# Second feed-forward product of a hybrid decoder step: the sample tokens' matmuls spread over four column groups of the array

## The chip, the cores and the metric

The kernel runs on the eight cores of one Trainium2 chip. Every core runs the same program on its own share of the tokens, and the cores do not talk to each other. The metric is the device time of one execution in microseconds, taken from the slowest core. A core has a matrix engine (PE, with its weight loads shown apart as PEld), a vector engine (DVE), a scalar engine (ACT), a general-purpose engine (POOL) and a queue engine (SP). PE writes its results into PSUM, which has eight banks of 128 partitions by 512 float32 numbers.

## What is computed

One layer of a decoder on 8192 prompt tokens and 128 sample tokens, with a model width of 2048. The part that matters here is the end of the layer:

```
x1 = layer_norm(DEEPNORM_ALPHA * x + mix, ln1_g, ln1_b)
ff = jnp.einsum('btf,fd->btd', jnp.square(jax.nn.relu(jnp.einsum('btd,df->btf', x1, w_ff1))), w_ff2)
pe = jnp.einsum('btp,pd->btd', p, w_pe) * jax.nn.sigmoid(jnp.einsum('btd,de->bte', x1, w_pe_gate))
x2 = layer_norm(DEEPNORM_ALPHA * x1 + ff + pe, ln2_g, ln2_b)
```

`w_ff1` is 2048 x 8192 and `w_ff2` is 8192 x 2048. Each core has 1024 prompt tokens and 16 sample tokens, 1040 in all; both kinds go through the same weights.

## The kernel before

**Tiles.** The tokens of a core form nine token tiles: tiles 0 to 7 with 128 prompt tokens each, and tile 8 with the 16 sample tokens. After the first half of the layer (projections, the two recurrent head groups, output projection, first layer norm), `X1` holds the residual in float32 with tokens on partitions, and `X1T` its transpose in bfloat16. The gate product (L960 and L962, eight column blocks of 256) adds the `pe` term into `X1`.

**Feed-forward.** The 8192 hidden columns are worked off in eight slices (`fs`) of eight blocks of 128 (`fl`). In a slice the first product (L984) makes, for each `fl`, the hidden values of 512, 512 and 16 tokens, sixteen matmuls each, with the weights as the stationary operand; ACT takes the ReLU (L988), DVE squares it into `HT` (L989). Then comes the second product (L1002): for each of four blocks of 512 output columns (`cb`) and each token tile, eight matmuls with the tile's hidden values as the stationary operand (128 x 128, or 128 x 16 for tile 8) and 512 columns of `w_ff2` as the moving one, summed in one PSUM bank. DVE adds the bank to `X1` (L1006), for tile 8 on 16 partitions. So tile 8 takes eight matmuls of 512 columns in each of the 32 pairs of slice and column block, as many as a full tile.

**The last slice** is cut in two: token tiles 0 to 5 for all four column blocks, then tiles 6 to 8 for all four, with the `w_ff2` blocks loaded a second time. Behind it stands the second layer norm, tile by tile: statistics on DVE (L892, four instructions a tile, and L895), the inverse deviation on ACT (L896, L897), a shift on DVE (L898), scale and shift of the 128 x 2048 tile on ACT (L899), the multiply by the gain on DVE (L900), the addition of the bias on POOL (L901), and the store from SP (L73).

**Order.** A list scheduler in the kernel (`schedule`) orders each engine's instructions from a table of costs, and semaphores join the engines. An operation names what it reads and writes, and PSUM banks are such names: the next user of a bank waits until the last one has been read. `bank()` hands out five banks in turn to all products; two more (`PB`) serve bfloat16 transposes and one (`PSX`) a sum in the first half. The weights come by DMAs issued on POOL, in order, into four buffers `W1` and three buffers `WB`; a DMA waits on POOL until PE has finished with the buffer. `SIG` is one buffer between ACT and DVE.

Of the kernel before, what the change touches and what calls it, by code (L numbers as in the profile page):

```python
# [5 lines left out]
F32 = mybir.dt.float32  # L6
BF16 = mybir.dt.bfloat16
AF = mybir.ActivationFunctionType
ALU = mybir.AluOpType
# [242 lines left out]
def build_program(dbg=False):  # L252
# [29 lines left out]
    P = Prog(nc)  # L282
    AR = Arena(nc, 206 * 1024)
    PS = [nc.alloc_psum_tensor("ps%d" % i, [128, 512], F32) for i in range(5)]
    PSX = nc.alloc_psum_tensor("psx", [128, 512], F32)
    PB = [nc.alloc_psum_tensor("pb%d" % i, [128, 1024], BF16) for i in range(2)]
    st = dict(ps=0, pb=0, ev=0, wr=0)

    def bank():
        i = st["ps"]; st["ps"] = (i + 1) % 5  # L290
        return PS[i], "PS%d" % i
# [259 lines left out]
    for hh in range(8):  # L551
# [10 lines left out]
        for tt in range(8):  # L562
            ps, pk = proj_tm(Wv, wvk, tt, 128)
# [6 lines left out]
        for j in range(2):  # L570
            ps, pk = bank()

            def acc(e, ps=ps, j=j):
                for c in range(8):
# [4 lines left out]
                 r=[pk, "C"], w=["SINIT%d_%d" % (hh, j)])  # L579
# [370 lines left out]
    for cb in range(8):  # L950
        s = cb % 3
# [19 lines left out]
    w1_v = w_ff1.rearrange("(dt p) f -> p dt f", p=128)  # L971
    w2_v = w_ff2.rearrange("(ft p) c -> p ft c", p=128)
    w1i = 0
    for fs in range(8):
        for fl in range(8):
            ft = fs * 8 + fl
            s = w1i % 4; w1i += 1
            P.dma("pool", W1[s][:], w1_v[:, :, ft * 128:(ft + 1) * 128], w=["W1_%d" % s], sem="W1_%d" % s, cost=5.5)
            for t0, n in ((0, 512), (512, 512), (1024, 16)):
                ps, pk = bank()  # L980

                def mm(e, ps=ps, s=s, t0=t0, n=n):
                    for dt in range(16):
                        ins = e.matmul(ps[:, 0:n], W1[s][:, dt, :], X1T[:, dt, t0:t0 + n], start=(dt == 0), stop=(dt == 15))  # L984
                    return ins
                tiles = range(t0 // 128, (t0 + n - 1) // 128 + 1)
                P.op("pe", mm, r=["W1_%d" % s] + [k for tt in tiles for k in x1t_keys(tt)], w=[pk], cost=0.3 + 16 * n / 2400.0)
                P.op("act", lambda e, ps=ps, n=n: e.activation(SIG[:, 0:n], ps[:, 0:n], AF.Relu), r=[pk], w=["SIG", "SIG2"])  # L988
                P.op("dve", lambda e, fl=fl, t0=t0, n=n: e.tensor_tensor(HT[:, fl, t0:t0 + n], SIG[:, 0:n], SIG[:, 0:n], ALU.mult), r=["SIG", "SIG2"], w=["HT%d_%d" % (fl, t0)])  # L989
        groups = [list(range(9))] if fs < 7 else [[0, 1, 2, 3, 4, 5], [6, 7, 8]]  # L990
        for gi, grp in enumerate(groups):
            for cb in range(4):
                s = (fs * 4 + cb + 2 + gi) % 3
                P.dma("pool", WB[s][:], w2_v[:, fs * 8:(fs + 1) * 8, cb * 512:(cb + 1) * 512], w=["WB%d" % s], sem="WB%d" % s, cost=9.0)
                for tt in grp:
                    np_ = 128 if tt < 8 else 16
                    t0k = (tt // 4) * 512 if tt < 8 else 1024
                    ps, pk = bank()

                    def mm(e, ps=ps, tt=tt, np_=np_, s=s):  # L1000
                        for fl in range(8):
                            ins = e.matmul(ps[0:np_, :], HT[:, fl, tt * 128:tt * 128 + np_], WB[s][:, fl, :], start=(fl == 0), stop=(fl == 7))  # L1002
                        return ins
                    P.op("pe", mm, r=["WB%d" % s] + ["HT%d_%d" % (fl, t0k) for fl in range(8)], w=[pk], cost=2.0)
                    dst = X1[0:np_, tt, cb * 512:(cb + 1) * 512]
                    P.op("dve", lambda e, dst=dst, ps=ps, np_=np_: e.tensor_tensor(dst, dst, ps[0:np_, :], ALU.add), r=[pk, "X1_%d" % tt], w=["X1_%d" % tt])  # L1006
# [94 lines left out]
```

How the kernel before makes its waits and increments, by code:

```python
        def run(eng_name, e):  # L172
            seen = {}
            for i in order[eng_name]:
                op = ops[i]
                need = {}
                for d in op["deps"]:
                    p = ops[d]
                    if p["dma_sem"] is not None:
                        key, val = ("d", p["dma_sem"]), p["target"]
                    else:
                        key, val = ("e", p["eng"]), p["ms"]
                    if val > need.get(key, 0):
                        need[key] = val
                for key, val in need.items():
                    if seen.get(key, 0) >= val:
                        continue
                    sm = dsem[key[1]] if key[0] == "d" else esem[key[1]]
                    e.wait_ge(sm, val)
                    stats["waits"] += 1
                    seen[key] = val
                ins = op["fn"](e)
                if op["dma_sem"] is not None:
                    ins.then_inc(dsem[op["dma_sem"]], 16)
                elif op["has_dep"]:
                    ins.then_inc(esem[op["eng"]], 1)
            if eng_name == "sp":
                for k, c in self.dma_sem_count.items():
                    if seen.get(("d", k), 0) < 16 * c:
                        e.wait_ge(dsem[k], 16 * c)
```

## Time and profile before

| | us |
|---|---|
| median of three runs | 2936.91 |
| the three runs | 2871.92, 3161.9, 2936.91 |
| span of the profiled execution, slowest core | 2863.8 |
| lowest run less that span | 8.1 |

The span runs from the first to the last instruction of a core. The time of the profiled execution itself is not listed apart; the lowest of the runs lies 8.1 us above its span, which is taken for what lies around a span. In the profile, a row names the line of the kernel, the engine, the operation and the tile it writes and reads (`arena` is any buffer on chip, `ps` a PSUM bank); "128*16 128x512" is a matmul with a stationary operand of 128 rows by 16 columns and a moving operand of 512 columns.

### The profile page before, as it was taken

Reading aid. Unit: us, or ns where it says so; the run is one execution under the profiler, and the core shown is the slowest. Engines: PE = TensorE matmul, PEld = TensorE weight load, DVE = VectorE, ACT = ScalarE, POOL = GpSimd, SP = SyncE. Lnnn points to the kernel's source line nnn. Section 1 sums busy time; section 2 is a strip of 40 time slices with the busy share of each in tenths; the row PEclk is TensorE's granted clock in tenths of the full one; section 3 lists DMA queues with packets and bytes.
Section 4 is the critical chain, followed back from the end, with each engine's and each line's share of the span. In section 5 each row is a group of like instructions: output and inputs, shape, how many; then the busy total and the mean of one; then the engine's idle time right before and its main releaser. Section 6 shows DMA issues by size and latency. Waiting matters only on the chain.

```text
span 2863.8 us, 42398 instructions; the slowest of 8 cores (2827.2 to 2863.8 us)
## 1 busy us (share of the span) xinstructions
PE 2355.7 (82%) x14978; PEld 1323.8 (46%) x15148; DVE 1011.2 (35%) x2325; ACT 531.2 (19%) x1265; POOL 456.2 (16%) x430
## 2 busy tenths in 40 slices
PE   0799928887797887868649659999999999999993
PEld 0567716453463534435214447744444444444441
DVE  0422115444434435352611911222323233232337
ACT  0111111322324323232400411110010100101013
POOL 1121012122021000000000533311010110101007
PEclk9999958797797777868569879999999999999996
DMA  7466283655636655452394093466565755646644
GB/s 89 71 68 67 30 115 60 140 70 139 123 72 151 118 86 106 81 110 43 97 208 74 1 140 51 63 66 75 67 73 69 72 69 65 76 65 66 78 55 149
DMA packets 376721, 244.72 MB, mean 85 GB/s; under 512 B 142434, under 2 KB 370930, under 8 KB 373794
## 3 DMA queue, kind: packets, MB, share of 16 engines
q0 software_dynamic: 299408, 148.59, 43.8%
q1 hardware_dynamic: 77106, 93.40, 11.3%
q8 instruction: 126, 2.06, 0.3%
q14 instruction: 81, 0.66, 0.1%
HBM read 346.30 MB, written 44.24 MB: 136 GB/s over the span
## 4 chain that ended last, share of the span: by engine, by line
PE 73%; DMA 14%; DVE 5%; issue 4%; ACT 2%; POOL 1%; POOLq 0%; SPq 0%; DVEq 0%; ACTq 0%
PE ps L1002 17%; PE ps L984 16%; PE ps L469 13%; PE ps L433 12%; PE ps L871 4%; PE ps L960 4%; DMA C_s<-arena 2%; DMA arena<-x_pre 2%; DMA arena<-x_own 2%; DMA arena<-st_ret 2%; DMA retS_s<-arena 1%; DMA arena<-w_out 1%; PE psx L723 1%; DVE arena L716 1%; DMA arena<-w_pe_gate 1%
## 5 line engine op out<-in xcount | busy, mean ns | idle before, releaser
L1002 PE MATMUL ps<-arena 128*128 128x512 bf16 (+1 forms) x2256 | 500.9, 379 | 3.7 <-issue 1.3
L984 PE MATMUL ps<-arena 128*128 128x512 bf16 (+1 forms) x3015 | 466.0, 308 | 3.3 <-issue 0.2
L433 PE MATMUL ps<-arena 128*128 128x512 bf16 (+1 forms) x1995 | 368.2, 337 | 14.3 <-DVE arena L446 4.3
L469 PE MATMUL ps<-arena 128*128 128x256 bf16 (+1 forms) x3328 | 369.8, 273 | 0.0
L1002 PEld LDWEIGHTS ps<-arena 128*128 128x128 bf16 (+1 forms) x2304 | 218.1, 97 | 282.6 <-issue 24.3
L469 PEld LDWEIGHTS ps<-arena 128*128 128x128 bf16 (+1 forms) x3328 | 321.8, 97 | 42.9 <-issue 1.9
L984 PEld LDWEIGHTS ps<-arena 128*128 128x128 bf16 x3072 | 226.5, 97 | 245.4 <-issue 3.8
L1006 DVE TENSOR_TENSOR arena<-arena,ps 128x512 f32<-128x512 f32 (+1 forms) x288 | 197.1, 686 | 283.7 <-PE ps L1002 283.7
L433 PEld LDWEIGHTS ps<-arena 128*128 128x128 bf16 x2048 | 166.1, 100 | 198.6 <-issue 44.0
L73 POOL DMA_DIRECT2D arena<-w_ff x100 | 104.8, 1050 | 866.6 <-PE ps L1002 483.3
L988 ACT ACTIVATE arena<-ps 128x512 f32<-128x512 f32 (+1 forms) x192 | 88.2, 459 | 815.6 <-PE ps L984 744.5
L989 DVE TENSOR_TENSOR arena<-arena 128x512 bf16<-128x512 f32 (+1 forms) x192 | 99.8, 520 | 363.1 <-ACT arena L988 363.1
L960 PE MATMUL ps<-arena 128*128 128x256 bf16 (+1 forms) x1152 | 139.3, 275 | 27.6 <-DMA arena<-w_pe_gate 19.3
L871 PE MATMUL ps<-arena 128*128 128x512 bf16 (+1 forms) x564 | 125.6, 382 | 33.0 <-DMA arena<-w_out 32.4
L309 DVE CAST arena<-ps 128x256 bf16<-128x256 f32 (+2 forms) x116 | 50.3, 433 | 288.8 <-PE ps L469 256.1
L421 PE MATMUL ps<-arena 128*128 128x128 bf16 (+1 forms) x272 | 30.2, 299 | 145.8 <-DMA arena<-x_pre 85.2
L960 PEld LDWEIGHTS ps<-arena 128*128 128x128 bf16 (+1 forms) x1152 | 110.6, 98 | 46.8 <-issue 32.6
L629 POOL TENSOR_TENSOR arena<-arena 128x256 bf16<-128x256 f32 (+1 forms) x72 | 48.4, 672 | 490.4 <-DVE arena L628 190.6
L711 PE MATMUL ps<-arena 16*128 16x256 bf16 x256 | 67.4, 379 | 71.2 <-DVE arena L716 44.1
L716 DVE SCALAR_TENSOR_TENSOR arena<-arena,ps 128x512 f32<-128x512 f32 x128 | 90.7, 712 | 98.9 <-DMA arena<-st_ret 58.1
L73 POOL DMA_DIRECT2D arena<-w_in x49 | 57.3, 1175 | 386.5 <-PE ps L469 175.6
L901 POOL TENSOR_TENSOR arena<-arena 128x2048 f32<-128x2048 f32 (+1 forms) x18 | 96.2, 5356 | 76.1 <-DVE arena L898 49.0
(192 smaller groups left out, 1931.9 us busy)
## 6 DMA issues: line engine op xcount, KB each, us to landing
arena<-w_in POOLq DMA_DIRECT2D x48, 1024.0 KB, 12.1
arena<-w_ff POOLq DMA_DIRECT2D x36, 1024.0 KB, 9.3
arena<-w_ff POOLq DMA_DIRECT2D x64, 512.0 KB, 7.8
arena<-st_ret SPq DMA_DIRECT2D x64, 256.0 KB, 3.4
retS_s<-arena SPq DMA_DIRECT2D x64, 256.0 KB
arena<-st_C SPq DMA_DIRECT2D x64, 256.0 KB, 2.9
C_s<-arena SPq DMA_DIRECT2D x64, 256.0 KB
arena<-x_own SPq DMA_DIRECT2D x4, 2048.0 KB, 11.4
```

The source lines that it names most:

```text
L73: return self._add(eng, lambda e: e.dma_start(out=out, in_=in_), r, w, dma_sem=sem, cost=cost)
L433: ins = e.matmul(ps[:, 0:n], W[:, dt, ct * 128:(ct + 1) * 128], XT[:, dt, t0:t0 + n], start=(dt == 0), stop=(dt == 15))
L469: ins = e.matmul(ps[0:np_, 0:ncols], XT[:, dt, tt * 128:tt * 128 + np_], W[:, dt, 0:ncols], start=(dt == 0), stop=(dt == 15))
L716: P.op("dve", lambda e: e.scalar_tensor_tensor(flat, flat, scal, pst[:, 0:512], ALU.mult, ALU.add), r=[pks, "SST%d" % sl, "IWB"], w=["SST% ...
L871: ins = e.matmul(ps[0:np_, :], ACT_T[:, kt, tt * 128:tt * 128 + np_], ring[s][:, kt, :], start=(kt == 0), stop=(kt == nk - 1))
L901: P.op("pool", lambda e: e.tensor_tensor(xv, xv, LNB[0:np_, :], ALU.add), r=[xk, "LNB"], w=[xk], cost=4.0)
L960: e.matmul(ps[0:np_, 0:256], X1T[:, dt, tt * 128:tt * 128 + np_], Wb[:, dt, :], start=(dt == 0), stop=(dt == 15))
L984: ins = e.matmul(ps[:, 0:n], W1[s][:, dt, :], X1T[:, dt, t0:t0 + n], start=(dt == 0), stop=(dt == 15))
L988: P.op("act", lambda e, ps=ps, n=n: e.activation(SIG[:, 0:n], ps[:, 0:n], AF.Relu), r=[pk], w=["SIG", "SIG2"])
L989: P.op("dve", lambda e, fl=fl, t0=t0, n=n: e.tensor_tensor(HT[:, fl, t0:t0 + n], SIG[:, 0:n], SIG[:, 0:n], ALU.mult), r=["SIG", "SIG2"], w ...
L1002: ins = e.matmul(ps[0:np_, :], HT[:, fl, tt * 128:tt * 128 + np_], WB[s][:, fl, :], start=(fl == 0), stop=(fl == 7))
L1006: P.op("dve", lambda e, dst=dst, ps=ps, np_=np_: e.tensor_tensor(dst, dst, ps[0:np_, :], ALU.add), r=[pk, "X1_%d" % tt], w=["X1_%d" % tt])
```

## The change

Tile 8 leaves the loop of full tiles. It gets four banks of its own, one for each column block, which stay open over all eight slices. The eight matmuls of a pair of slice and column block are dealt out to four column groups of the array: `fl` 0 and 4 to columns 0 to 31 (output partitions 0 to 15), 1 and 5 to columns 32 to 63 (partitions 32 to 47), and so on. DVE reads these banks in the last slice alone, with four additions of 16 partitions for each column block. All other products of the feed-forward part share the remaining four banks. In every slice tile 8 stands first in the list of tiles, and in the last slice it belongs to the first of the two parts.

```diff
+    FB = [(PS[0][:], "PS0"), (PS[1][:], "PS1"), (PS[2][:], "PS2"), (PB[1][:].bitcast(F32), "PB1")]
+    SB = [(PS[3][:], "PS3"), (PS[4][:], "PS4"), (PSX[:], "PSX"), (PB[0][:].bitcast(F32), "PB0")]
...
-                ps, pk = bank()
+                ps, pk = fbank()
...
-        groups = [list(range(9))] if fs < 7 else [[0, 1, 2, 3, 4, 5], [6, 7, 8]]
+        groups = [[8, 0, 1, 2, 3, 4, 5, 6, 7]] if fs < 7 else [[8, 0, 1, 2, 3, 4, 5], [6, 7]]
...
-                    np_ = 128 if tt < 8 else 16
-                    t0k = (tt // 4) * 512 if tt < 8 else 1024
-                    ps, pk = bank()
+                    if tt == 8:
+                        sb, sk = SB[cb]
+
+                        def smm(e, sb=sb, s=s, fs=fs):
+                            for fl in range(8):
+                                g = fl % 4
+                                ins = e.matmul(sb[32 * g:32 * g + 16, :], HT[:, fl, 1024:1040], WB[s][:, fl, :],
+                                               start=(fs == 0 and fl < 4), stop=(fs == 7 and fl >= 4), tile_position=(0, 32 * g))
+                            return ins
+                        P.op("pe", smm, r=["WB%d" % s] + ["HT%d_1024" % fl for fl in range(8)], w=[sk], cost=0.6)
+                        if fs == 7:
+                            dst = X1[0:16, 8, cb * 512:(cb + 1) * 512]
+                            for g in range(4):
+                                P.op("dve", lambda e, dst=dst, sb=sb, g=g: e.tensor_tensor(dst, dst, sb[32 * g:32 * g + 16, :], ALU.add), r=[sk, "X1_8"], w=["X1_8"])
+                        continue
+                    np_ = 128
+                    t0k = (tt // 4) * 512
+                    ps, pk = fbank()
```

In the changed kernel the first product is on L992, the second on L1025, the sample tokens' matmuls on L1010, their additions on L1017, and the additions of full tiles on L1029.

On PE, the end of the kernel before: the last block of the first product, and the second product of the last slice (the last row is the end of the program).

```order
L984 MATMUL ps<-arena 128x16 x16
L1002 MATMUL ps<-arena 128x512 x208
L1002 MATMUL ps<-arena 16x512 x8
L1002 MATMUL ps<-arena 128x512 x16
L1002 MATMUL ps<-arena 16x512 x8
L1002 MATMUL ps<-arena 128x512 x16
L1002 MATMUL ps<-arena 16x512 x8
L1002 MATMUL ps<-arena 128x512 x16
L1002 MATMUL ps<-arena 16x512 x8
```

The same place now, on PE, up to the first full tile of the last column block of the first part (`pb` and `psx` are banks too).

```order
L1025 MATMUL ps<-arena 128x512 x24
L1025 MATMUL pb<-arena 128x512 x8
L1010 MATMUL ps<-arena 16x512 x8
L1025 MATMUL ps<-arena 128x512 x16
L1010 MATMUL ps<-arena 16x512 x8
L1025 MATMUL ps<-arena 128x512 x8
L1025 MATMUL pb<-arena 128x512 x8
L1025 MATMUL ps<-arena 128x512 x24
L1025 MATMUL pb<-arena 128x512 x8
L1010 MATMUL psx<-arena 16x512 x8
...
L1010 MATMUL pb<-arena 16x512 x8
```

The four sample groups of the last slice have moved from the second part, behind tiles 6 and 7, into the first, in front of or between the tiles 0 to 5; the second part now has tiles 6 and 7 alone, 16 matmuls for each column block.

On DVE, the stretch of the last slice from the first full tile of the last column block to the first multiply of the layer norm, before:

```order
L1006 TENSOR_TENSOR arena<-arena,ps 128x512 x18
L892 BN_STATS arena<-arena 128x6 x4
L1006 TENSOR_TENSOR arena<-arena,ps 128x512
L895 BN_AGGR arena<-arena 128x2
L892 BN_STATS arena<-arena 128x6 x4
L1006 TENSOR_TENSOR arena<-arena,ps 128x512 x2
...
L892 BN_STATS arena<-arena 128x6 x4
L1006 TENSOR_TENSOR arena<-arena,ps 128x512 x2
L900 TENSOR_TENSOR arena<-arena 128x2048
```

And the same stretch on DVE now:

```order
L1017 TENSOR_TENSOR arena<-arena,pb 16x512 x4
L1029 TENSOR_TENSOR arena<-arena,ps 128x512
L892 BN_STATS arena<-arena 128x6 x4
L1029 TENSOR_TENSOR arena<-arena,pb 128x512
L895 BN_AGGR arena<-arena 128x2
...
L892 BN_STATS arena<-arena 128x6 x4
L1029 TENSOR_TENSOR arena<-arena,ps 128x512 x2
L900 TENSOR_TENSOR arena<-arena 128x2048
L1029 TENSOR_TENSOR arena<-arena,pb 128x512
```

Four additions of the sample tokens now stand in front of the addition that completes tile 0, and with it in front of the first statistics; between the first statistics and the first L900 there are eight additions of full tiles where there were seven.

On PE in the gate product, after the tenth token tile (tile 0 of the second column block), one block of the first product has moved forward, since its bank is no longer in one ring with the gate product's. The rows now:

```order
L960 MATMUL ps<-arena 128x256 x16
L962 MATMUL ps<-arena 128x256 x2
L992 MATMUL pb<-arena 128x512 x16
L960 MATMUL ps<-arena 128x256 x16
L962 MATMUL ps<-arena 128x256 x2
```

Sixteen matmuls stand there that came after the gate product before; on PE nothing else has moved in that product.

## Rows read from the trace of the kernel before

**Rows 1.** The page: span, busy time by engine, and the last chain by engine and line.

```profile
span 2863.8 us, 42398 instructions; the slowest of 8 cores (2827.2 to 2863.8 us)
PE 2355.7 (82%) x14978; PEld 1323.8 (46%) x15148; DVE 1011.2 (35%) x2325; ACT 531.2 (19%) x1265; POOL 456.2 (16%) x430
...
PE 73%; DMA 14%; DVE 5%; issue 4%; ACT 2%; POOL 1%; POOLq 0%; SPq 0%; DVEq 0%; ACTq 0%
PE ps L1002 17%; PE ps L984 16%; PE ps L469 13%; PE ps L433 12%; PE ps L871 4%; PE ps L960 4%; DMA C_s<-arena 2%; DMA arena<-x_pre 2%; DMA arena<-x_own 2%; DMA arena<-st_ret 2%; DMA retS_s<-arena 1%; DMA arena<-w_out 1%; PE psx L723 1%; DVE arena L716 1%; DMA arena<-w_pe_gate 1%
```

**Rows 2.** Groups by line and shape, 1800 to 2864 us: busy us, mean ns | idle before.

```profile
L1002 PE MATMUL ps<-arena 128*128 128x512 bf16 x2000 | 443.5, 379 | 3.7 <-issue 1.3 <-DMA arena<-w_ff 0.3
...
L1002 PE MATMUL ps<-arena 128*16 128x512 bf16 x256 | 60.6, 379 | 0.0
...
L1006 DVE TENSOR_TENSOR arena<-arena,ps 16x512 f32<-16x512 f32 x32 | 21.6, 674 | 31.7 <-PE ps L1002 31.7
L1002 PEld LDWEIGHTS ps<-arena 128*16 128x16 bf16 x256 | 20.4, 89 | 37.7 <-issue 13.6
```

**Rows 3.** Weight loads in time, 2022 to 2085 us: start us, length us, instructions, idle before.

```profile
2022.68 13.50 PEld L1002 LDWEIGHTS ps<-arena 128*128 128x128 bf16 x64
2036.60 1.39 PEld L1002 LDWEIGHTS ps<-arena 128*16 128x16 bf16 x8 [0.42 <-issue]
2038.43 13.49 PEld L1002 LDWEIGHTS ps<-arena 128*128 128x128 bf16 x64 [0.43 <-issue]
2052.34 1.39 PEld L1002 LDWEIGHTS ps<-arena 128*16 128x16 bf16 x8 [0.42 <-issue]
```

**Rows 4.** Windows: length; PE, PEld, DVE, ACT, POOL busy; granted clock, DMA share, GB/s.

```profile
1971.11:1971.51 0.40, 0.40 (x17) 0.39 (x16) 0.00 (x0) 0.13 (x1) 0.00 (x0) 1.00 1.24 207
...
2022.68:2085.50 62.82, 62.40 (x289) 27.25 (x291) 24.81 (x37) 0.65 (x2) 3.77 (x4) 1.00 0.43 60
```

**Rows 5.** Weight loads in time, the last slice.

```profile
2751.44 44.58 PEld L1002 LDWEIGHTS ps<-arena 128*128 128x128 bf16 x208
```

**Rows 6.** The chain that ended last, in time: start us, length us.

```profile
2798.89 10.37 DMA arena<-w_ff
2809.26 0.14 issue
2809.40 0.59 PE ps L1002 x2
```

**Rows 7.** DVE in time, from 2784 us.

```profile
2784.60 0.69 DVE L1006 TENSOR_TENSOR arena<-arena,ps 128x512 f32<-128x512 f32 x1 [1.11 <-PE ps L1002]
2785.39 2.47 DVE L892 BATCH_NORM_STATS2 arena<-arena 128x6 f32<-128x512 f32 x4
...
2799.61 2.28 DVE L900 TENSOR_TENSOR arena<-arena 128x2048 f32<-128x2048 f32 x1
...
2823.37 4.77 DVE L892 BATCH_NORM_STATS2 arena<-arena 128x6 f32<-128x512 f32 x8
2828.07 4.46 DVE L900 TENSOR_TENSOR arena<-arena 128x2048 f32<-128x2048 f32 x2
```

**Rows 8.** POOL in time, from 2799 us.

```profile
2802.04 4.55 POOL L901 TENSOR_TENSOR arena<-arena 128x2048 f32<-128x2048 f32 x1 [2.28 <-DVE arena L900]
2809.35 11.53 POOL L901 TENSOR_TENSOR arena<-arena 128x2048 f32<-128x2048 f32 x2 [2.75 <-DVE arena L900]
2823.18 4.52 POOL L901 TENSOR_TENSOR arena<-arena 128x2048 f32<-128x2048 f32 x1 [2.30 <-DVE arena L898]
2830.47 30.40 POOL L901 TENSOR_TENSOR arena<-arena 128x2048 f32<-128x2048 f32 x5 [2.77 <-DVE arena L900]
```

**Rows 9.** First four `w_ff` loads: issue ns, first and last issue; time to landing.

```profile
L73 POOL DMA_DIRECT2D arena<-w_ff x4: 1200/1209/1220, 1663.1 to 1666.5; - x4
...
DMA to landing us min/median/max: 39.4/45.0/47.6
```

**Rows 10.** Weight loads in time: end of the gate product's tenth token tile.

```profile
1709.64 0.21 PEld L962 LDWEIGHTS ps<-arena 128*128 128x128 bf16 x2
```

More of the change, by code:

```diff
@@ L973, in build_program, with fbank @@
     w1i = 0
+    FB = [(PS[0][:], "PS0"), (PS[1][:], "PS1"), (PS[2][:], "PS2"), (PB[1][:].bitcast(F32), "PB1")]
+    SB = [(PS[3][:], "PS3"), (PS[4][:], "PS4"), (PSX[:], "PSX"), (PB[0][:].bitcast(F32), "PB0")]
+    fbi = [0]
+    def fbank():
+        i = fbi[0]; fbi[0] = (i + 1) % 4
+        return FB[i]
     for fs in range(8):
```

## The prediction

> **What bounds the kernel now.** I read the page first, for the busy shares and the last chain: PE is busy for 82% of the span of 2863.8 us and makes up 73% of the chain, and the two lines of the feed-forward part lead it, L1002 with 17% and L984 with 16% [rows 1]. So PE time taken out of that part should come off the end. The second view is the groups by shape in the feed-forward part: the sample tokens' second product is 256 matmuls of 128*16 by 512, each 379 ns long, exactly as long as those of a full tile [rows 2]. The third is the order in time of the weight loads, because durations overlap and only starts tell what a matmul costs. In one run of 208 full-tile loads of the last slice, 44.58 us less one load of 0.10 makes 207 steps: 0.215 us per matmul [rows 5]. One column block, from one sample group to the next, takes 2052.34 - 2036.60 = 15.74 us [rows 3]; 64 full-tile matmuls are 64 x 0.215 = 13.76, so the eight sample matmuls occupy PE for 1.98 us. Eight steps are 1.72; the other 0.26 is lost where the shape changes to 16 columns and back (the loads pause 0.42 us at each change [rows 3], against some 0.12 between steady ones). PE hardly waits here: 62.40 us busy of 62.82, at a granted clock of 1.00 [rows 4]. The fourth view is the end of the kernel on DVE and POOL, which the change also touches.
>
> **The change, part by part.** *The sample matmuls.* The count stays at 256 and so does the width of 512 columns. What can go is their standing in line. If four column groups stream side by side, eight matmuls are two waves of 0.215 us, plus the spacing at which PE starts them. Rows 4 show that spacing at its shortest, in a first-product block that is 16 columns wide: sixteen weight loads with their matmuls start within 0.40 us, or 0.025 us a pair, so four starts span 0.075 us, well inside a wave. The two changes of shape stay, 0.26 us. A group then costs 2 x 0.215 + 0.075 + 0.26 = 0.77 us instead of 1.98: 1.21 us saved. No row of before shows two column groups at work at once, so the saving lies between nothing and that; I take 1.21, because the rows do show the other half of what it needs, loads and starts far faster than one per 0.215 us.
>
> The Trainium skill has a price for it where the trace has none. "TensorE: Matmul & The Clock Gate", Part 3, gives a measured speedup of 2.38 for three column tiles and 3.07 for four row tiles; by the latter a group would be 1.72 / 3.07 + 0.26 = 0.82 us, an estimate from that page, and the 28 groups below would save 32.5 us.
>
> *Seven slices of eight* hold 28 groups: 28 x 1.21 = 34 us, all on PE, on the path. The second product of the last slice therefore starts 34 us earlier.
>
> *DVE work.* Thirty-two additions of 16 partitions (674 ns each [rows 2]) become sixteen, all in the last slice. In slices 0 to 6 this is worth nothing: DVE is busy for 24.81 of 62.82 us there [rows 4], and the additions are covered by matmuls; without that cover they would cost 0.67 us each.
>
> *Banks.* Full tiles now turn through four banks instead of five. A tile takes 8 x 0.215 = 1.72 us on PE and its addition 0.69 [rows 7], so a bank is free again about one tile later; even four sample additions in a row (2.7 us) stay inside the three tiles of slack. I cost it at nothing; if the cover failed, a wait of some 2 us for each column block of the last slice would appear, 8 us in all at most.
>
> *One first-product block moved into the gate product.* Its weights are the second of the four `w_ff` loads: issued from 1663.1 us on and landing 39.4 to 47.6 us later [rows 9], that is by about 1709 us, while PE ends the tenth tile at 1709.85 [rows 10]. No wait, then: 16 x 0.215 = 3.4 us are spent earlier and saved later. Bounds: 3 us either way.
>
> *The last slice and the tail.* Here part of the gain is given back. Count from the start of the second product (2751.44 us before [rows 5]). Before, tile 0 of the last column block is the nineteenth full tile, 19 x 1.72 = 32.7 us, and its addition starts at 33.2 (2784.60 [rows 7]); the statistics follow, and the first L900 at 48.2 (2799.61). Now four sample groups stand ahead of that tile, 4 x 0.77 = 3.1 us, so PE has it at 35.8; and on DVE the four sample additions stand ahead of its own. They start when the fourth group ends, 18 x 1.72 + 3.1 = 34.1, and last 2.7 us, so tile 0's addition starts at 36.8: 3.6 us later than before. One more full-tile addition lies before the first L900: 0.7 more, 4.3 in all.
>
> From that L900 on, the tail has no slack. L900 on DVE and L901 on POOL run one at a time: two L901 with an L900 beside them take 11.53 us, which is 2 x 4.52 + 2.28 and a little [rows 7, 8]. Nine of each, alone, are about 9 x 2.27 + 9 x 4.52 = 61.1 us, and from the first L900 at 2799.61 to the end of the last L901 at 2830.47 + 30.40 = 2860.87 there are 61.3 us. What delays the first L900 delays the end by as much. Besides, the block of eight statistics (4.77 us [rows 7]) had four L900 ahead of it and now has three, with the last full-tile addition right before; POOL will run dry there for about 1 us more. Together the tail is 5.5 us longer, between 0 (DVE makes it up) and 10.
>
> The second part of the last slice is late for another reason, which does not count: its third `w_ff2` load waits for the fourth column block to be done, 44.4 us into the slice, takes about 10 us (10.37 in the chain before [rows 6]), and PE, now with two tiles a block, is there after 51. PE waits about 3 us, but ends at 62 to 63 us, as before (63), and the tail's statistics of tiles 6 and 7 are only reached at about 71.
>
> *Sum.* 34 - 5.5 = 28.5 us off the span: 2863.8 becomes 2835. With the 8.1 us around it, 2871.9 becomes 2843 us. That is for an execution like the profiled one; the median of the three runs, 2936.91, lies 65 us above the lowest, and so may that of the changed kernel.
>
> **The rivals.** *No overlap.* The column groups take turns as tiles do now. A group stays at 1.98 us, nothing is saved in seven slices, and the last slice has 7.9 us of groups ahead of tile 0 instead of 3.1: tail 5.5 + 4.8, or 10. Time 2871.9 + 10 = 2882 us. For it: all the rows show is one stream after another. Against: a load needs no free array, since loads of the same shape start in every 0.215 us step while a matmul of 0.379 us runs [rows 3, 5]. The Trainium skill has a rule on this side: "TensorE: Matmul & The Clock Gate", Part 3, says that a weight load overlaps running matmuls only when its row group differs, and these four share all rows. By that rule the trace disagrees: loads over all 128 rows run beside matmuls over the same rows [rows 3]; so I give it little.
>
> *Two at a time.* If the moving operands of only two groups can be read at once, a group is 4 x 0.215 + 0.025 + 0.26 = 1.15 us; 28 x 0.83 = 23 us saved, tail 7: 2856 us.
>
> *Slower: every change of column group costs like a change of shape.* Half of 0.26 us, seven more times a group, and no overlap: 1.98 + 7 x 0.13 = 2.89 us, 28 x 0.91 = 25.5 us lost, and 11.6 us of groups ahead of tile 0 in the last slice, tail 14: 2911 us. It decides as soon as a change costs more than the overlap it buys; against it stands that the 0.26 us fall where the stationary width changes [rows 3], which it does not from one column group to the next.
>
> **How the numbers follow.** Full overlap 0.77 (2843, its own range 2832 to 2856), no overlap 0.12 (2882), two at a time 0.07 (2856), slower 0.04 (2911). The range runs from 2826, the likeliest without its tail cost (2838) and 0.4% for the spread of runs, to 2906, past the case without overlap by as much again as the spread. A measurement of this kernel tells about 2% from no change: below 2814 is faster, above 2929 slower. No case reaches either by itself, so 0.89 lies within; 0.08 faster, if the spread helps, and 0.03 slower.
>
> **What would show it.** Right: on L1010 matmuls start in fours about 25 ns apart and a column block of the middle slices takes 14.5 us instead of 15.74; the last slice starts 34 us earlier; the first L900 stands about 52.5 us after its start, not 48.2. Wrong: sample matmuls 0.215 us apart, a column block still at 15.7, or pauses between the groups; PE waiting for PSUM banks on L1025; PE idle at the early block of the gate product; an end that follows the 34 us in full, which would mean that the tail had slack.

## The result, and the profile after

The changed kernel takes 2862.62 us, the median of four runs (2857.95 to 2869.4). The ratio to the kernel before, on the same chip, is 0.9931 with a 95% interval of 0.9908 to 0.9954: about 20 us less, inside the 2% that count as no change. The plain median of the runs of before (2910.27) holds two slow executions (3161.9 and 2936.91), which the ratio leaves out. The forecast was 2843, range 2826 to 2906.

The page of the changed kernel, span and busy times, to be held against [rows 1]:

```profile
span 2867.9 us, 42447 instructions; the slowest of 8 cores (2806.4 to 2867.9 us)
PE 2335.6 (81%) x15148; PEld 1308.1 (46%) x15148; DVE 1010.3 (35%) x2309; ACT 532.6 (19%) x1265; POOL 451.1 (16%) x430
...
L992 PE MATMUL ps<-arena 128*128 128x512 bf16 (+1 forms) x2304 | 361.0, 310 | 4.8 <-DVE arena L966 4.8
L1025 PE MATMUL ps<-arena 128*128 128x512 bf16 x1536 | 344.4, 380 | 3.6 <-DMA arena<-w_ff 3.6
```

PE is busy 20 us less (or more than that: the page of before has 14978 matmuls to 15148 loads, so some of its matmuls are not in the trace), yet this span is 4 us longer than the one before. The first product's row has something new: 4.8 us of idle time, ended by DVE's L966, a line of the gate product. To see where the time went I cut the span at three places that each kernel has, always at the first weight load: of the gate product, of the second product in slice 0, and of the second product in slice 7. Slowest core of each profile, us; the last column goes over all eight cores:

| kernel | up to gate product | gate product and first product of slice 0 | slices 0 to 6 from there | last slice to the end | gate product to the end, eight cores |
|---|---|---|---|---|---|
| before | 1687.5 | 213.7 | 850.2 | 112.3 | 1175.6 to 1178.7 |
| changed | 1713.3 | 221.6 | 814.2 | 118.7 | 1152.7 to 1159.5 |
| e1_oldest | 1688.3 | 215.2 | 814.2 | 118.7 | 1147.5 to 1148.7 |
| e2_one_group | 1686.5 | 228.8 | 850.2 | 122.1 | 1192.0 to 1201.2 |
| e3_two_groups | 1695.1 | 220.8 | 826.1 | 118.7 | 1165.7 to 1178.6 |
| e4_ring_only | 1684.8 | 220.6 | 850.2 | 112.3 | 1182.9 to 1193.2 |
| e5_samples_last | 1709.9 | 215.6 | 814.2 | 119.8 | 1148.7 to 1150.2 |
| e6_early_samples | 1718.1 | 215.7 | 814.2 | 117.8 | 1145.7 to 1147.8 |
| e7_pb_first | 1705.5 | 216.3 | 814.2 | 118.7 | 1148.9 to 1150.3 |
| e8_tail_as_before | 1693.9 | 214.8 | 814.2 | 112.3 | 1141.3 to 1142.5 |

The change saves 36.0 us in slices 0 to 6 and gives back 8.0 at the gate product and 6.3 in the tail: 21.7 us. The first column is not the change's: up to there the instructions are the same, and it goes from 1639.5 to 1718.1 over the cores of these profiles.

**The saving.** Weight loads in time in a middle slice (start us, length us, engine, line, operation, shapes, count, idle before), to be held against [rows 3]:

```profile
1963.99 0.11 PEld L1010 LDWEIGHTS psx<-arena 128*16 128x16 bf16 x8 [0.42 <-issue]
1964.53 4.86 PEld L1025 LDWEIGHTS ps<-arena 128*128 128x128 bf16 x24 [0.43 <-issue]
...
1978.44 0.11 PEld L1010 LDWEIGHTS pb<-arena 128*16 128x16 bf16 x8 [0.42 <-issue]
```

And the matmuls of the first of these groups on PE:

```profile
1963.99 0.61 PE L1010 MATMUL psx<-arena 128*16 128x512 bf16 x8
```

A column block takes 1978.44 - 1963.99 = 14.45 us instead of 15.74; less 13.76 for 64 full-tile matmuls, a sample group costs 0.69 us. All eight loads are over within 0.11 us, and the eight matmuls, 0.38 us each, within 0.61: the last starts 0.23 us after the first, one step of 0.215 and next to nothing more. Two waves, then, four matmuls in each; taken one by one in the trace, the four of a wave start within 0.01 us.

**The loss at the gate product.** PE there, changed kernel:

```profile
1872.06 0.38 PE L962 MATMUL ps<-arena 128*16 128x256 bf16 x2
1877.28 17.45 PE L992 MATMUL ps<-arena 128*128 128x512 bf16 x96 [4.84 <-DVE arena L966]
```

DVE, and then POOL, in the same stretch:

```profile
1868.29 0.42 DVE L966 TENSOR_TENSOR arena<-ps,arena 128x256 f32<-128x256 f32 x1 [1.11 <-POOL arena L968]
1874.96 0.42 DVE L966 TENSOR_TENSOR arena<-ps,arena 128x256 f32<-128x256 f32 x1 [6.24 <-POOL arena L968]
1876.49 0.42 DVE L966 TENSOR_TENSOR arena<-ps,arena 128x256 f32<-128x256 f32 x1 [1.11 <-POOL arena L968]
```

```profile
1873.06 0.91 POOL L73 DMA_DIRECT2D arena<-w_ff  x1 [5.01 <-PE ps L962]
1874.00 0.72 POOL L968 TENSOR_TENSOR arena<-arena 128x256 f32<-128x256 f32 x1
```

Read from the bottom: POOL stands 5.01 us at the issue of a weight DMA until PE has ended the gate product; only then comes its addition L968, then DVE's L966, which reads a PSUM bank, one tile about every 1.6 us. PE starts when the L966 of 1876.49 (tile 6) has given back its bank, PS0. Before, the same jam was there, but PE ran past it. PE, DVE and POOL of the kernel before, at the same place:

```profile
1842.22 0.38 PE L962 MATMUL ps<-arena 128*16 128x256 bf16 x2
1842.76 58.63 PE L984 MATMUL ps<-arena 128*128 128x512 bf16 x376 [0.16 <-issue]
```

```profile
1845.12 0.42 DVE L966 TENSOR_TENSOR arena<-ps,arena 128x256 f32<-128x256 f32 x1 [6.26 <-POOL arena L968]
```

```profile
1843.22 0.91 POOL L73 DMA_DIRECT2D arena<-w_ff  x1 [5.02 <-PE ps L962]
```

The difference is which bank comes next. The gate product's last five tiles use the banks PS3, PS4, PS0, PS1, PS2 in this order. The one ring of before went on with PS3, the oldest and already read; the new ring `FB` starts with PS0, PS1, PS2, the three newest. And the idle time has a second price. Windows of the changed kernel (length; PE, PEld, DVE, ACT, POOL busy; granted clock, DMA share, GB/s):

```profile
1877.25:1882.75 5.50, 5.47 (x13) 1.90 (x14) 0.84 (x2) 0.63 (x2) 2.03 (x3) 0.50 1.03 167
1882.75:1934.98 52.23, 52.23 (x356) 25.37 (x355) 11.62 (x22) 10.41 (x23) 8.03 (x7) 1.00 0.77 71
```

After 4.84 us of idle the granted clock is 0.50, 1.2 instead of 2.4 GHz, for thirteen matmuls, 0.42 us each instead of 0.215: 2.7 us more. Together 7.5 us of the 8.0.

**The tail.** Start of the last slice's second product; DVE; POOL, to be held against [rows 5, 7, 8]:

```profile
2749.20 4.87 PEld L1025 LDWEIGHTS ps<-arena 128*128 128x128 bf16 x24
```

```profile
2783.12 3.04 DVE L1017 TENSOR_TENSOR arena<-arena,pb 16x512 f32<-16x512 f32 x4
2786.20 0.69 DVE L1029 TENSOR_TENSOR arena<-arena,ps 128x512 f32<-128x512 f32 x1
...
2801.85 2.28 DVE L900 TENSOR_TENSOR arena<-arena 128x2048 f32<-128x2048 f32 x1
2804.05 0.68 DVE L1029 TENSOR_TENSOR arena<-arena,pb 128x512 f32<-128x512 f32 x1
2804.65 6.28 DVE L900 TENSOR_TENSOR arena<-arena 128x2048 f32<-128x2048 f32 x1
```

```profile
2804.28 4.50 POOL L901 TENSOR_TENSOR arena<-arena 128x2048 f32<-128x2048 f32 x1 [6.00 <-DVE arena L900]
2811.07 4.53 POOL L901 TENSOR_TENSOR arena<-arena 128x2048 f32<-128x2048 f32 x1 [2.29 <-DVE arena L898]
2820.16 4.54 POOL L901 TENSOR_TENSOR arena<-arena 128x2048 f32<-128x2048 f32 x1 [4.55 <-DVE arena L900]
2828.06 36.88 POOL L901 TENSOR_TENSOR arena<-arena 128x2048 f32<-128x2048 f32 x6 [3.37 <-DVE arena L900]
```

Tile 0's last addition comes 37.0 us after the start of the slice (33.2 before), behind the sample additions; the first L900 at 52.65 (48.2 before). From there to the end of the last L901 it is 2864.94 - 2801.85 = 63.1 us, 1.8 more than before. The waits of POOL between its additions that the rows mark are 2.29 + 4.55 + 3.37 = 10.2 us, where they were 2.75 + 2.30 + 2.77 = 7.8 [rows 8]; the short ones inside the merged rows are 0.5 us less, so POOL is dry for 1.8 us more in all.

### The profile page after: what moved, and what is told of

Read it like the earlier page. It is cut to its first block, busy times and chain, and to the rows that moved or that the text cites. A ratio compares the mean times of both kernels' runs of the same rounds, so it can differ in the third digit from the quotient of the medians.

```text
span 2867.9 us, 42447 instructions; the slowest of 8 cores (2806.4 to 2867.9 us)
## 1 busy us (share of the span) xinstructions
PE 2335.6 (81%) x15148; PEld 1308.1 (46%) x15148; DVE 1010.3 (35%) x2309; ACT 532.6 (19%) x1265; POOL 451.1 (16%) x430
## 4 chain that ended last, share of the span: by engine, by line
PE 71%; DMA 16%; DVE 5%; issue 4%; ACT 2%; POOL 1%; POOLq 0%; SPq 0%; DVEq 0%; ACTq 0%
PE ps L469 13%; PE ps L992 12%; PE ps L433 11%; PE ps L1025 11%; PE ps L871 4%; PE ps L960 4%; PE pb L992 4%; PE pb L1025 4%; DMA C_s<-arena 3%; DMA arena<-x_pre 2%; DMA arena<-x_own 2%; DMA retS_s<-arena 2%; DMA arena<-st_ret 2%; DMA arena<-w_pe_gate 1%; DMA arena<-st_C 1%
## 5 line engine op out<-in xcount | busy, mean ns | idle before, releaser
L433 PE MATMUL ps<-arena 128*128 128x512 bf16 (+1 forms) x2048 | 376.6, 338 | 10.6 <-DVE arena L446 4.3
L992 PE MATMUL ps<-arena 128*128 128x512 bf16 (+1 forms) x2304 | 361.0, 310 | 4.8 <-DVE arena L966 4.8
L1025 PE MATMUL ps<-arena 128*128 128x512 bf16 x1536 | 344.4, 380 | 3.6 <-DMA arena<-w_ff 3.6
L469 PEld LDWEIGHTS ps<-arena 128*128 128x128 bf16 (+1 forms) x3328 | 321.7, 97 | 42.9 <-issue 1.9
L992 PEld LDWEIGHTS ps<-arena 128*128 128x128 bf16 x2304 | 171.7, 97 | 190.0 <-issue 8.7
L433 PEld LDWEIGHTS ps<-arena 128*128 128x128 bf16 x2048 | 165.7, 100 | 200.1 <-issue 45.0
L1025 PEld LDWEIGHTS ps<-arena 128*128 128x128 bf16 x1536 | 147.2, 98 | 191.0 <-issue 20.7
L1029 DVE TENSOR_TENSOR arena<-arena,ps 128x512 f32<-128x512 f32 x192 | 131.5, 686 | 197.9 <-PE ps L1025 197.8
L996 ACT ACTIVATE arena<-ps 128x512 f32<-128x512 f32 (+1 forms) x144 | 66.3, 460 | 691.9 <-PE ps L992 645.2
L871 PE MATMUL ps<-arena 128*128 128x512 bf16 (+1 forms) x576 | 128.0, 385 | 32.1 <-DMA arena<-w_out 32.1
L960 PEld LDWEIGHTS ps<-arena 128*128 128x128 bf16 (+1 forms) x1152 | 110.9, 98 | 50.2 <-issue 35.5
L992 PE MATMUL pb<-arena 128*128 128x512 bf16 (+1 forms) x768 | 124.5, 309 | 0.0
L1025 PE MATMUL pb<-arena 128*128 128x512 bf16 x512 | 120.9, 379 | 0.0
```

The source lines that it names most:

```text
L433: ins = e.matmul(ps[:, 0:n], W[:, dt, ct * 128:(ct + 1) * 128], XT[:, dt, t0:t0 + n], start=(dt == 0), stop=(dt == 15))
L469: ins = e.matmul(ps[0:np_, 0:ncols], XT[:, dt, tt * 128:tt * 128 + np_], W[:, dt, 0:ncols], start=(dt == 0), stop=(dt == 15))
L871: ins = e.matmul(ps[0:np_, :], ACT_T[:, kt, tt * 128:tt * 128 + np_], ring[s][:, kt, :], start=(kt == 0), stop=(kt == nk - 1))
L960: e.matmul(ps[0:np_, 0:256], X1T[:, dt, tt * 128:tt * 128 + np_], Wb[:, dt, :], start=(dt == 0), stop=(dt == 15))
```

## The experiments

My theory after the result: the overlap works in full, the tail costs what was forecast, and the missing 8 us are the handover of the banks at the gate product's end. Rivals: the loss comes from having four banks instead of five anywhere, or from the early block of the first product; and the gain could have another source than the overlap. The experiments ran on three chips, each beside the kernel before, whose median was 2868.07 us with e1 to e4, 2888.76 with e5 to e7 and 2871.01 with e8; so compare their ratios, or the stages of the table, and not their times.

**Which banks come first (e1_oldest).** From the changed kernel:

```diff
-    FB = [(PS[0][:], "PS0"), (PS[1][:], "PS1"), (PS[2][:], "PS2"), (PB[1][:].bitcast(F32), "PB1")]
-    SB = [(PS[3][:], "PS3"), (PS[4][:], "PS4"), (PSX[:], "PSX"), (PB[0][:].bitcast(F32), "PB0")]
+    FB = [(PS[3][:], "PS3"), (PS[4][:], "PS4"), (PB[1][:].bitcast(F32), "PB1"), (PS[0][:], "PS0")]
+    SB = [(PS[1][:], "PS1"), (PS[2][:], "PS2"), (PSX[:], "PSX"), (PB[0][:].bitcast(F32), "PB0")]
```

> The changed kernel with the same eight banks dealt out otherwise: the first product starts in PS3 and PS4, which the gate product's last tiles left longest ago, instead of PS0 to PS2, which they used last. Theory (the bank handover stalls PE at the end of the gate product and halves its clock for a while): from the first matmul of the gate product to the first of the second product 214 us as in the kernel before, instead of 221.7; no PE wait for L966 ahead of L992; column block 14.45 us and tail 118 us as in the changed kernel; 7 to 8 us faster than it. Rival (four banks are too few for the first product, or the block that moved into the gate product disturbs it): that stretch stays above 219 us and the time within 2 us of the changed kernel.

Measured: 2840.31 us, ratio 0.9900 (0.9882 to 0.9918). PE at the end of its gate product:

```profile
1843.26 0.38 PE L962 MATMUL ps<-arena 128*16 128x256 bf16 x2
1843.57 10.53 PE L992 MATMUL ps<-arena 128*128 128x512 bf16 x48
1855.78 4.00 PE L992 MATMUL ps<-arena 128*128 128x512 bf16 x32 [1.67 <-ACT arena L996]
```

The wait of 4.84 us is gone and the granted clock stays at 1.00; a wait of 1.67 us remains, three blocks later. The stage takes 214.5 to 215.8 us on the eight cores, against 219.7 to 226.6. Still four banks, so it is their order.

**The handover without the rest (e4_ring_only).** The kernel before, with the four-bank ring for both feed-forward products and nothing else of the change (the early block of the first product comes with this ring):

```diff
+    FB = [(PS[0][:], "PS0"), (PS[1][:], "PS1"), (PS[2][:], "PS2"), (PB[1][:].bitcast(F32), "PB1")]
...
-                ps, pk = bank()
+                ps, pk = fbank()
```

> The kernel before with one thing of the change alone: its feed-forward products, tile 8 among them, turn through PS0, PS1, PS2 and PB1 instead of the five banks. Theory (bank handover): first matmul of the gate product to first of the second product 221 us instead of 213.7, with a PE wait for L966 and a stretch at the lower clock; column block 15.74 us and tail 112 us unchanged; 7 to 8 us slower than the kernel before. Rival (the stall comes with the sample tokens' matmuls, not with the banks): no difference, within 2 us.

Measured: 2874.98 us, ratio 1.0027 (1.0012 to 1.0042), some 8 us slower than before by the ratio. Slices 0 to 6 and the tail are as before to 0.1 us; the loss is all in the stage of the gate product, with the same row:

```profile
1848.09 17.09 PE L991 MATMUL ps<-arena 128*128 128x512 bf16 x96 [4.84 <-DVE arena L966]
```

**How many groups overlap (e2_one_group, e3_two_groups).** The changed kernel with one column group, and in e3_two_groups with two (`fl % 2`); start, stop and the number of additions follow:

```diff
-                                g = fl % 4
+                                g = fl % 1
...
-                            for g in range(4):
+                            for g in range(1):
```

> The changed kernel with all eight sample matmuls in the first column group, still in four open banks, and one addition instead of four for each column block of the last slice. Theory (the gain is the overlap of column groups): a column block is back at 15.74 us, the seven first slices are 36 us longer than in the changed kernel, the time some 37 us above it (1.3%), and 10 us above the kernel before. Rival (the gain comes from fewer additions or from the open banks): column block 14.5 us, time within 5 us of the changed kernel.

> The changed kernel with the eight sample matmuls in two column groups instead of four (four waves instead of two). Theory (a group costs waves of 0.215 us and the two changes of shape): 4 x 0.215 + 0.26 = 1.12 us a group, column block 14.9 us, 0.43 us more than with four groups, 12 us more over the seven slices and 12 to 14 us more in all. Rival (a fixed cost decides, so that two groups do as well as four): 14.45 us and no difference; rival (streams of two groups do not overlap): 15.74 us.

Measured: e2_one_group 2890.87 us, ratio 1.0069 (1.0046 to 1.0093); e3_two_groups 2859.88, ratio 0.9965 (0.995 to 0.998). One sample group in each, e2 then e3, on PE:

```profile
2052.64 1.89 PE L1010 MATMUL ps<-arena 128*16 128x512 bf16 x8
```

```profile
2048.92 1.03 PE L1010 MATMUL ps<-arena 128*16 128x512 bf16 x8
```

Less the last matmul of 0.38, the starts span 1.51 us (7 steps of 0.215), 0.65 (3 steps) and, with four groups, 0.23 (1 step). So a group is its number of waves times 0.215 plus 0.26, and slices 0 to 6 follow: 850.2, 826.1, 814.2 us. One group alone in open banks saves nothing; the gain is the overlap. Its 20 us of loss are the handover, a longer tail (122.1) and, on its slowest core, a wait told of next.

**The early block (e7_pb_first).** e1_oldest with `PB1` first in the ring, so that the block inside the gate product has 512 tokens, as in the changed kernel:

```diff
-    FB = [(PS[3][:], "PS3"), (PS[4][:], "PS4"), (PB[1][:].bitcast(F32), "PB1"), (PS[0][:], "PS0")]
+    FB = [(PB[1][:].bitcast(F32), "PB1"), (PS[3][:], "PS3"), (PS[4][:], "PS4"), (PS[0][:], "PS0")]
```

> As e1_oldest, but the ring of the full tiles begins with the bank of its own (PB1), so that the early first-product block in the gate product is one of 512 tokens, as in the changed kernel, and behind the gate product come the oldest two banks and one of the three newest. Theory (the early block costs nothing, only the banks behind the gate product do): from the start of the gate product to the first second-product load 213 to 216 us, as e1_oldest, total within 3 us of e1_oldest. Rival (the early block of 512 tokens disturbs the gate product and is part of the loss): 218 us or more, total 4 us or more above e1_oldest.

Measured: ratio 0.989 (0.9869 to 0.9911); the stage takes 216.0 to 217.4 us, between the two expectations and nearer to the theory: 1.3 us above e1_oldest. PE behind its gate product:

```profile
1868.44 3.61 PE L992 MATMUL ps<-arena 128*128 128x512 bf16 x16 [0.91 <-DVE arena L966]
1874.14 3.61 PE L992 MATMUL pb<-arena 128*128 128x512 bf16 x15 [2.09 <-ACT arena L996]
```

These two waits, less the one of 1.67 us in e1_oldest, are the 1.3 us: banks again. The block itself costs nothing here, where it waits for nothing. It differs in one thing from the changed kernel's: it needs the first of the `w_ff` loads, that one the second. And the second is not always there. The block in the changed kernel on core 7 (loads) and on core 3 (matmuls), and in e3_two_groups on core 7:

```profile
1736.23 3.23 PEld L992 LDWEIGHTS pb<-arena 128*128 128x128 bf16 x16
```

```profile
1685.24 5.30 PE L992 MATMUL pb<-arena 128*128 128x512 bf16 x16 [4.32 <-DMA arena<-w_ff]
```

```profile
1704.01 5.72 PE L992 MATMUL pb<-arena 128*128 128x512 bf16 x16 [10.99 <-DMA arena<-w_ff]
```

On the slowest core there is no wait; on core 3, which reaches the gate product 54 us earlier, PE stands 4.32 us, and 10.99 in the worst row of these profiles. This is where the 226.6 us of the changed kernel's core 3 come from. That core ends early here (2818.3 us), so the time doesn't show it; in e2_one_group the slowest core had such a wait (5.55 us). To be early is not enough for it: core 5 of the changed kernel is earlier still and does not wait. Its four `w_ff` loads land 32.2 to 44.3 us after their issue, those of core 3 34.9 to 49.1; why they differ is not shown.

**The tail, three ways.** First the sample groups back to the end of the last slice (e5_samples_last, from e1_oldest):

```diff
-        groups = [[8, 0, 1, 2, 3, 4, 5, 6, 7]] if fs < 7 else [[8, 0, 1, 2, 3, 4, 5], [6, 7]]
+        groups = [[8, 0, 1, 2, 3, 4, 5, 6, 7]] if fs < 7 else [[0, 1, 2, 3, 4, 5], [6, 7, 8]]
```

> The oldest banks first, as in e1_oldest, and in the last slice the four sample groups go back into the second part, behind tiles 6 and 7. Theory (the tail has no slack from the first L900 on): that L900 is back at about 48.5 us after the start of the last slice's second product (52.6 in the changed kernel, 48.2 before), and the end follows it: the last slice takes 113 to 116 us instead of 118.7, with the twelve extra additions of 16 partitions hidden beside L901; total 3 to 5 us under e1_oldest. Rival (the tail is as long as DVE's whole work, and it doesn't matter where the additions stand): the first L900 comes at 48.5 but the twelve additions, 12 x 0.76 = 9 us, then lie between the L900s, and the last slice takes 118 to 121 us; total no better than e1_oldest.

Measured: ratio 0.9908 (0.9892 to 0.9925). My theory fell, and the rival's 118 to 121 us hold. The first L900 does come at 48.7 us, but the last slice takes 119.8. POOL after it:

```profile
2790.86 4.53 POOL L901 TENSOR_TENSOR arena<-arena 128x2048 f32<-128x2048 f32 x1 [4.06 <-DVE arena L900]
2804.21 4.51 POOL L901 TENSOR_TENSOR arena<-arena 128x2048 f32<-128x2048 f32 x1 [8.82 <-DVE arena L900]
```

Between the first two L900 DVE works off eight sample additions of 0.68 us and other things, and POOL runs dry for 8.82 us. From the first L900 to the end of the last L901 it is 68.2 us instead of 61.3: of twelve additions more, 8.2 us, 6.9 arrive at the end.

Then the other way: all sample groups of the last slice are asked for by the start of the second column block (PE reaches the fourth 12 us after the third; e6_early_samples, from e1_oldest):

```diff
...
+                elif cb == 0:
+                    load_w2(0, 0)
+                    load_w2(1, 0)
+                    load_w2(2, 0)
+                    sample(0)
+                elif cb == 1:
+                    load_w2(3, 0)
+                    sample(1)
+                    sample(2)
+                    sample(3)
...
```

> The oldest banks first, and in the last slice the sample groups of the second to fourth column block all stand at the start of the second column block, ahead of tile 0 there, so that their additions are done on DVE before tile 0 of the last column block. Theory (the first L900 sets the end): only the PE time of the groups (4 x 0.69 = 2.8 us) is still ahead of tile 0's addition, no longer four additions of 0.7 us; the first L900 comes at 50 to 51.5 us instead of 52.6 and the last slice takes 116 to 118 us instead of 118.7, total 1 to 2.5 us under e1_oldest. Rival (DVE's work or a wait for the weights sets the tail): 118.7 us as before, or later by what PE waits for the fourth w_ff block at the start of the second column block.

Measured: 2857.24 us, ratio 0.9884 (0.9867 to 0.9901). The additions of the fourth group are off DVE well before tile 0:

```profile
2772.34 3.04 DVE L1018 TENSOR_TENSOR arena<-arena,pb 16x512 f32<-16x512 f32 x4 [0.80 <-PE pb L1011]
...
2799.60 2.28 DVE L900 TENSOR_TENSOR arena<-arena 128x2048 f32<-128x2048 f32 x1
```

The first L900 comes at 50.5 to 51.5 us (slice start 2748.12 on this core), the last slice takes 116.9 to 117.8: 1.0 us later for the one is 0.9 for the other.

Last, slices 0 to 6 as in e1_oldest with their sixteen additions in slice 6, and the last slice as in the kernel before (e8_tail_as_before, from e1_oldest):

```diff
...
-                    if tt == 8:
+                    if tt == 8 and fs < 7:
...
-                                               start=(fs == 0 and fl < 4), stop=(fs == 7 and fl >= 4), tile_position=(0, 32 * g))
+                                               start=(fs == 0 and fl < 4), stop=(fs == 6 and fl >= 4), tile_position=(0, 32 * g))
...
-                        if fs == 7:
+                        if fs == 6:
...
```

> The oldest banks first; slices 0 to 6 with four column groups, whose four sums are added to X1 in slice 6, under its matmuls; the last slice as in the kernel before: the sample tokens as one 16-column group a column block at the end of the second part, one addition each, here through the ring of four banks. Theory (the whole lengthening of the tail, 118.7 instead of 112.3 us, comes from where the last slice puts the sample groups and their additions, and not from four banks instead of five): the first L900 comes 48.2 us after the start of the last slice's second product and the last slice takes 112 to 113 us; slices 0 to 6 take 814 us as before in the other kernels with four groups, the sixteen additions in slice 6 stay hidden; from the start of the gate product to the end 1141 to 1143 us (1152.7 to 1159.5 in the changed kernel, 1147.5 to 1148.7 in e1_oldest, 1145.7 to 1147.8 in e6_early_samples), ratio to before 0.985 to 0.988. Rival (four banks, or the sixteen additions in slice 6, cost time as well): the last slice takes 114 us or more, or slices 0 to 6 take 816 us or more.

Measured: the stages to the tenth, 814.2 and 112.3 us, and 1141.3 to 1142.5 from the gate product to the end. The timed ratio, 0.99 (0.9881 to 0.992; 2842.73 us), is not below the others: here the expectation of 0.985 to 0.988 missed. DVE in slice 6, and POOL at the end:

```profile
2614.47 3.03 DVE L1017 TENSOR_TENSOR arena<-arena,ps 16x512 f32<-16x512 f32 x4
2617.53 1.29 DVE L1029 TENSOR_TENSOR arena<-arena,ps 128x512 f32<-128x512 f32 x2
```

```profile
2780.76 11.52 POOL L901 TENSOR_TENSOR arena<-arena 128x2048 f32<-128x2048 f32 x2 [2.69 <-DVE arena L900]
2794.58 4.53 POOL L901 TENSOR_TENSOR arena<-arena 128x2048 f32<-128x2048 f32 x1 [2.30 <-DVE arena L898]
2801.87 30.40 POOL L901 TENSOR_TENSOR arena<-arena 128x2048 f32<-128x2048 f32 x5 [2.77 <-DVE arena L900]
```

POOL's rows are those of [rows 8] again to within 0.1 us, so the changed kernel's 6.3 us in the tail came from where the sample work stood, not from four banks. By the stages it is the best of all, some 35 us under before; the timing doesn't separate e1, e6, e7 and e8, since the part ahead of the gate product differs by more between executions than they do. All four beat the kernel before, and the upper ends of their intervals (0.9918, 0.9901, 0.9911, 0.992) lie below the changed kernel's 0.9931, though only that of e6_early_samples lies below its interval (from 0.9908); that they beat it too rests on the stages, 5 to 13 us less on the slowest cores from the gate product on.

## Why the prediction was right or wrong

**The saving was right, a little too small.** Twenty-eight groups at 1.21 us made 34; they saved 1.29 each, 36.0 us. The mis-sized term is the spacing of 0.025 us a start, taken from loads that each had a 16-column matmul of their own beside them. In this group it is next to nothing; 2 x 0.215 + 0.26 is the whole of the 0.69. The Trainium skill's speedup for row tiles ("TensorE: Matmul & The Clock Gate", Part 3, 3.07) gave 0.82 as an estimate; the trace has 0.69, and the eight steps of 1.72 us shrank to 0.43, a factor of 4. The Trainium skill's rule in the same Part, as its list of what overlaps words it, that loads overlap running matmuls only when the row group differs, would have left nothing of the gain. By that rule the trace disagrees: eight loads over the same rows are over within 0.11 us, beside matmuls of 0.38 us that have just begun.

**The step that failed is "Banks", costed at nothing.** I asked there whether four banks come free fast enough in the second product, and that holds: no row of L1025 waits for a bank. I did not ask which banks the new ring hands to the first tiles behind the gate product. The bound I named, 8 us at most, was for another place, the last slice; that the loss is 8.0 us is chance. The cost is 4.84 us of waiting and some 2.7 at half the clock; e1_oldest takes it away, and e4_ring_only brings it without the sample tokens' new matmuls. The signs were there to be read: the kernel before had POOL waiting 5.02 us at a DMA issue and DVE 6.26 us behind it, with PE untouched only because its next bank was the oldest.

**The moved block** waits for nothing on the slowest core, as said, and costs nothing there (e7_pb_first), inside its 3 us. But "by about 1709 us" came from one core [rows 9, 10], and on some cores PE does wait.

**The tail** was forecast 5.5 us longer and is 6.3: the first L900 at 52.65 (52.5 said), POOL dry for 1.8 us more (1 said). "What delays the first L900 delays the end by as much" was nearly borne out by e6_early_samples, but it is half of the rule: e5_samples_last shows that DVE work behind it costs nearly as much.

**The sum.** 28.5 us were forecast, 21.7 came between the same cuts: 2.0 more saved, 8.0 lost to the banks, 0.8 more in the tail. Without the handover the sum stands: e1_oldest is 28.7 us faster by its ratio (1% of 2868.07) and 28.1 by the stages, in part by luck, since the 2.0 us more make up for the longer tail and for the 1.5 us that its gate stage is still above before. Of the 19.6 us between 2843 and the median of 2862.62, these steps explain 6.8; the other 12.8 lie in what I took as the base, one lowest run (2871.92) of a kernel whose part ahead of the gate product varies by more. By the ratio the kernel before takes 2862.62 / 0.9931 = 2882.5 us beside the changed one, and its medians beside the experiments lie between 2868 and 2889. The 8.1 us "around the span" were no such thing either: the profiled execution after took 2869.4 us with a span of 2867.9, 1.5 us around it. Why that first part varies was not tried and stays open.

Of the rivals, no overlap is as it was priced where it is made so: e2_one_group saves nothing in slices 0 to 6 and has the tail 10 us longer (122.1). For the changed kernel it is refuted by the same run, two at a time by e3_two_groups, and a price for each change of column group by the 0.26 us, which are the same with one, two and four groups.

## What to carry to other kernels

When a change regroups PSUM banks, look at the place where one phase hands over to the next: the first tiles of the new phase should get the banks that were read longest ago, and a wait that another engine has there without harm becomes PE's as soon as they don't. Sum up matmuls in column groups by waves: so many steps of one stream, and the change of shape once. In a tail where two engines take turns, put small additions under an earlier, PE-bound stage, since those in front of the first turn and those between the turns both reach the end.

## What the runs showed of the hardware that was not expected

- Four column groups that share all 128 rows stream at the same time with no cost of their own: eight matmuls of 512 columns in 0.61 us, eight weight loads in 0.11 us.
- The drop of the clock after 4.84 us without work on PE cost more than half as much as the wait itself: thirteen matmuls at a granted 0.50.
- An L900 that starts while an L901 runs takes 6.28 us instead of 2.28: it ends 2.15 us after that L901 does (2804.28 + 4.50), so it has its turn only then. The Trainium skill ("SBUF — State Buffer", "SBUF: two separate sides") calls the port pair that DVE and POOL share an exclusive lock for a whole instruction; by that rule the trace agrees.
